# The attention's bias rows are made and written out ahead of the first feature tile

**Profiler page.** The page is one execution under the profiler, slowest core; times in us unless marked ns, Lnnn a source line. Parts: engine busy times, 40 slices in busy tenths (PEclk is TensorE's granted clock), DMA queues, the critical chain, the costliest instruction groups (busy, mean ns, idle before and its releaser), DMA issues. The chain is left out here.

```text
span 1310.5 us, 23308 instructions
## 1 busy us (share of the span) xinstructions
PE 1211.2 (92%) x8623; PEld 913.4 (70%) x8623; DVE 761.4 (58%) x1366; ACT 580.9 (44%) x1048; POOL 196.0 (15%) x270
## 2 busy tenths in 40 slices
PE   5999999994899999999999868799999999999996
PEld 4568999994566776767767635567776667656885
DVE  2323555451746648658567328577777677765564
ACT  3322223420433443444344312677777677774332
POOL 1000000001011211211112000222332223210110
PEclk9999999997998999999999988899999999999999
DMA  6212325325520320311302129489999999962651
GB/s 211 83 54 66 97 84 150 101 62 104 179 71 2 101 84 16 100 52 48 100 7 77 49 68 384 167 303 364 379 362 383 367 378 365 356 238 99 222 180 65
DMA packets 92075, 215.51 MB, mean 164 GB/s; under 512 B 14955, under 2 KB 57659, under 8 KB 79086
## 3 DMA queue, kind: packets, MB, share of 16 engines
q1 hardware_dynamic: 74206, 171.91, 38.1%
q10 hardware_dynamic: 8320, 26.07, 5.4%
q0 software_dynamic: 9504, 16.93, 3.4%
HBM read 183.33 MB, written 45.68 MB: 175 GB/s over the span
## 5 line engine op out<-in xcount | busy, mean ns | idle before, releaser
L1829 DVE SCALAR_TENSOR_TENSOR expert_parts<-expert_weights,lasting,expert_parts 128x512 fp32r<-128x512 f32 x264 | 181.7, 747 | 47.1 <-ACT expert_parts L1821 30.3
L795 PE MATMUL psum<-split_parts 128*128 128x344 f32 x1224 | 196.6, 321 | 0.0
L1773 PE MATMUL psum<-expert_parts,row_parts 128*128 128x512 f32 x792 | 192.5, 399 | 4.2 <-DVE row_parts L1802 3.8
L795 PEld LDWEIGHTS psum<-split_parts 128*128 128x128 f32 x1224 | 193.8, 188 | 1.1 <-issue 0.6
L1821 ACT ACTIVATE expert_parts<-expert_weights,lasting 128x512 fp32r<-128x512 f32 x264 | 173.1, 713 | 29.0 <-DMA expert_weights<-in_w_up 16.4
L1773 PEld LDWEIGHTS psum<-expert_parts,row_parts 128*128 128x128 f32 x792 | 148.5, 191 | 35.8 <-DVE row_parts L1802 4.0
L1791 PE MATMUL psum<-expert_weights,experts 128*128 128x512 f32 x264 | 119.2, 594 | 3.6 <-DMA expert_weights<-in_w_down 2.5
L1445 PE MATMUL psum<-mix 128*128 128x512 f32 x256 | 121.1, 618 | 0.7 <-ACT mix L1311 0.7
L1496 PEld LDWEIGHTS psum<-mix 64*64 64x64 f32 x2560 | 85.4, 135 | 41.8 <-issue 41.5
L1496 PE MATMUL psum<-mix 64*64 64x64 f32 x2560 | 96.4, 222 | 14.6 <-DVE mix L1148 8.6
L1006 POOL TENSOR_TENSOR mix<-mix,lasting 128x8 f32<-128x8 f32 (+2 forms) x33 | 44.0, 1343 | 318.1 <-DVE mix L1104 243.3
(11 more groups left out here) (393 smaller groups left out, 1745.3 us busy)
## 6 DMA issues: line engine op xcount, KB each, us to landing
expert_weights<-in_w_gate SPq DMA_DIRECT2D x33, 1024.0 KB, 10.2
expert_weights<-in_w_up SPq DMA_DIRECT2D x33, 1024.0 KB, 22.0
expert_weights<-in_w_down SPq DMA_DIRECT2D x33, 1024.0 KB, 15.5
project<-in_w_in SPq DMA_DIRECT2D x18, 512.0 KB, 5.0
expert_weights<-ye_d SPq DMA_DIRECT2D x16, 512.0 KB, 5.8
conv_out_d<-project ACTq DMA_DIRECT2D x12, 512.0 KB, 3.1
mix<-conv_out_d SPq DMA_DIRECT2D x8, 768.0 KB, 7.5
until_mixed<-in_x_prompt SPq DMA_DIRECT2D x8, 512.0 KB, 4.9
```

Source lines behind the costliest of these rows:

```text
L795: mm = nc.tensor.matmul(thirds(u)[:, b], w[:, u, k, :], x[:, k, b * TB:(b + 1) * TB], start=(i == 0 and k == 0), stop=(i == 2 and k == KD ...
L1773: mm = nc.tensor.matmul(bank(2 + s.v), x[s.v][:, k, :], w[:, k], start=(k == 0 and i == 0), stop=(k == KD - 1 and i == 2))
L1829: mm = nc.vector.scalar_tensor_tensor(wguL[:, k].rearrange("p (i n) -> p i n", i=2), wgu[s.u][:, :, k], g_ffn[:, k:k + 1], wguH[:, k].bitc ...
```

**Starting point.**

- median of 3 runs: 1,308.56 us
- the profiled execution: 1,312.34 us, span 1,310.5 us
- TensorE matmul busy: 1,211.2 us (92% of the span)
- VectorE, ScalarE, GpSimd busy: 761.4, 580.9, 196.0 us
- granted TensorE clock, mean: 0.969
- SyncE's queue q1: 171.91 MB, 38.1% of 16 engines
- ScalarE's queue q10: 26.07 MB, 5.4%
- loads of input weights (512 KB): 5.0 us from issue to landing, median

**Task.**

```python
def head_bias(dist, rel_bias):               # rel_bias (32 buckets, 8 heads)
    b = rel_bias[t5_bucket(dist)].astype(jnp.float32)
    b = jnp.moveaxis(b, -1, 0)
    return b.reshape((ATT_KV_HEADS, GQA) + dist.shape)

def attn_prompt(q, k, v, rel_bias, att_sink):
    ...
    qi = jnp.arange(ATT_BLOCK)[:, None]
    kj = jnp.arange(2 * ATT_BLOCK)[None, :]
    dist = qi + ATT_BLOCK - kj
    ...
    s = jnp.einsum('bnqkgd,bnjkd->bnkgqj', qb, kk) * (HEAD_DIM ** -0.5) + head_bias(dist, rel_bias)
```

**Patch.** The load of the bias table moves to the small loads at the start, the matmul and the copy of the bias rows go behind the transposes just ahead of feature tile 0 (the copy from ScalarE to VectorE), and SyncE issues the write to DRAM between the weight loads of tiles 1 and 2. It waits for it and issues the four reads of the shifted rows behind the weight loads of tile 11. In the block of the last tiles their matmul, copy, write, wait and reads are gone.

```diff
--- before.py
+++ after.py
@@ -322,6 +322,7 @@
                 sp.dma_start(cst[:, P:], I["cst"][:, P:C_END]).then_inc(S("cst"), 16)
                 sp.dma_start(strow[0:24, :], I["state_conv"][0].rearrange("b j c -> (b j) c")).then_inc(S("small"), 16)
                 sp.dma_start(cwrow[0:48, :], I["conv_w"][0].rearrange("j (f c) -> (j f) c", c=P)).then_inc(S("small"), 16)
+                sp.dma_start(relb[0:32, :], I["rel_bias"]).then_inc(S("small"), 16)
                 with sp.Fori(1, 4) as n:
                     for u in range(2):
                         load_x(n, u, 2 * n + u)
@@ -334,11 +335,18 @@
 
                 for u in range(2):
                     load_w(0, u, D_Q + u * P)
+                sp.wait_ge(S("brow"), 1)
+                sp.dma_start(bias_d, bm(brow[0:AH], P)).then_inc(S("bias_out"), 16)
                 with sp.Fori(1, FT_DN // 2) as n:
                     for u in range(2):
                         load_w(n, u, D_Q + (2 * n + u) * P)
+                sp.wait_ge(S("bias_out"), 16)
+
+                skew = bias_d.rearrange("h p m -> h (p m)")[:, P - 1:P - 1 + P * (3 * P - 1)].rearrange("h (p m) -> p h m", m=3 * P - 1)
+                for g in range(2):
+                    for a in range(2):
+                        sp.dma_start(biasS[:, 4 * g + 2 * a:4 * g + 2 * a + 2], skew[:, 4 * g + a:4 * g + a + 3:2, 0:2 * P]).then_inc(L("biasS"), 16)
                 sp.dma_start(kc, I["cache_k"][0].rearrange("b t h d -> t b (h d)")).then_inc(L("kc"), 16)
-                sp.dma_start(relb[0:32, :], I["rel_bias"]).then_inc(L("kc"), 16)
                 sp.dma_start(sinkN, I["att_sink"][0].partition_broadcast(P)).then_inc(L("kc"), 16)
                 for b in range(DEC):
                     sp.dma_start(sinkR[b * AH:(b + 1) * AH], I["att_sink"][0].unsqueeze(1)).then_inc(L("kc"), 16)
@@ -387,15 +395,6 @@
                 sp.dma_start(O["cache_k_prompt"][0, 0].rearrange("t h d -> t (h d)"), cwrow).then_inc(S("o1"), 16)
                 sp.wait_ge(S("krow"), 2)
                 sp.dma_start(O["cache_k_sample"][0, :, P - 1].rearrange("b h d -> b (h d)"), knew[0:DEC]).then_inc(S("o1"), 16)
-
-                sp.wait_ge(S("brow"), 1)
-                sp.dma_start(bias_d, bm(brow[0:AH], P)).then_inc(S("bias_out"), 16)
-                sp.wait_ge(S("bias_out"), 16)
-
-                skew = bias_d.rearrange("h p m -> h (p m)")[:, P - 1:P - 1 + P * (3 * P - 1)].rearrange("h (p m) -> p h m", m=3 * P - 1)
-                for g in range(2):
-                    for a in range(2):
-                        sp.dma_start(biasS[:, 4 * g + 2 * a:4 * g + 2 * a + 2], skew[:, 4 * g + a:4 * g + a + 3:2, 0:2 * P]).then_inc(L("biasS"), 16)
                 sp.wait_ge(S("S1"), 1)
                 for a in range(2):
                     sp.dma_start(state_rows(O["state_S_sample"], a), S0[a * PR:(a + 1) * PR]).then_inc(L("states_out"), 16)
@@ -456,6 +455,7 @@
                     v.wait_ge(S(f"wfH{u}"), n + 1)
                     nc.vector.tensor_tensor(wfL[:, u], wf[:, u], wfH[:, u].bitcast(F32), ALU.subtract).then_inc(S(f"wfL{u}"), 1)
 
+                nc.vector.memset(relb[32:33, :], -BIG).then_inc(S("relb"), 1)
                 v.wait_ge(S("gains"), 96)
                 nc.vector.tensor_copy(even_odd(dtB), dtN.rearrange("p (f a) -> p a f", a=2)).then_inc(S("dtB"), 1)
                 def pair(n, cols0, cols1):
@@ -479,6 +479,7 @@
                 v.wait_ge(S("st_psum"), 1)
                 nc.vector.tensor_copy(stT, bank(6)[:, 0:24 * FT_DN].rearrange("p (f c) -> p f c", c=24)).then_inc(S("stT"), 1)
                 nc.vector.tensor_copy(cwT, bank(7)[:, 0:48].rearrange("p (j f) -> p f j", f=FT_DN)).then_inc(S("stT"), 1)
+                nc.vector.tensor_copy(brow[0:AH], bank(7)[0:AH, P:4 * P]).then_inc(S("brow"), 1)
                 v.wait_ge(S("stT"), 2)
 
                 def conv(n, u, ft):
@@ -538,9 +539,10 @@
                     ins.then_inc(S("dve_decode"), 1)
                     v.wait_ge(S("dve_decode"), tick[0])
 
-                chain(nc.vector.memset(relb[32:33, :], -BIG))
-                v.wait_ge(L("kc"), 16 * (3 + DEC))
-                nc.vector.tensor_copy(relr[0:33], bm(relb[0:33], DEC)).then_inc(S("relr"), 1)
+                v.wait_ge(L("kc"), 16 * (2 + DEC))
+                v.wait_ge(S("small"), 48)
+                v.wait_ge(S("relb"), 1)
+                nc.vector.tensor_copy(relr[0:33], bm(relb[0:33], DEC))
                 nc.vector.tensor_copy(sinkB.rearrange("p (g a f) -> p g a f", g=2, a=2), sinkN.rearrange("p (g f a) -> p g a f", g=2, a=2))
 
                 v.wait_ge(S("qk_in"), 32)
@@ -723,8 +725,6 @@
                 nc.scalar.activation(kcT[:, :, 0], kf[:, P + SEQ:], ACT.Copy).then_inc(S("kcT"), 1)
                 attention_out(2)
                 weights_high(8, 0)
-                act.wait_ge(S("bias_ps"), 1)
-                nc.scalar.activation(brow[0:AH], bank(6)[0:AH, 0:3 * P], ACT.Copy).then_inc(S("brow"), 1)
                 act.wait_ge(S("bg"), 32)
                 nc.scalar.activation(egD, gD, ACT.Exp).then_inc(S("egD"), 1)
                 attention_out(3)
@@ -772,11 +772,14 @@
                     pair(n)
                 project(4, 0)
 
-                pe.wait_ge(S("small"), 32)
+                pe.wait_ge(S("small"), 48)
+                pe.wait_ge(S("relb"), 1)
+                pe.wait_ge(S("cst"), 16)
                 pe.wait_ge(S("tok_out1"), 4)
                 for f in range(FT_DN):
                     nc.tensor.transpose(bank(6)[:, 24 * f:24 * f + 24], strow[0:24, f * P:(f + 1) * P], ident[0:24, 0:24])
-                nc.tensor.transpose(bank(7)[:, 0:48], cwrow[0:48, :], ident[0:48, 0:48]).then_inc(S("st_psum"), 1)
+                nc.tensor.transpose(bank(7)[:, 0:48], cwrow[0:48, :], ident[0:48, 0:48])
+                nc.tensor.matmul(bank(7)[0:AH, P:4 * P], relb[0:33, :], cst[0:33, C_HOT:C_HOT + 3 * P], start=True, stop=True).then_inc(S("st_psum"), 1)
 
                 pe.wait_ge(S("hnL0"), 5)
                 pe.wait_ge(S("hnL1"), 4)
@@ -855,30 +858,25 @@
                 def cached_keys():
                     pe.wait_ge(S("ksw"), 3)
                     pe.wait_ge(S("krow"), 2)
-                    pe.wait_ge(L("kc"), 16 * (3 + DEC))
+                    pe.wait_ge(L("kc"), 16 * (2 + DEC))
                     for b in range(DEC):
                         mm = nc.tensor.transpose(flat(6, 2)[:, b * P:(b + 1) * P], kc[:, b, :], ident)
                     mm.then_inc(S("kcT_ps"), 1)
 
-                def bias_rows():
+                def state_products():
                     pe.wait_ge(S("kcT"), 1)
-                    pe.wait_ge(S("relr"), 1)
-                    nc.tensor.matmul(bank(6)[0:AH, 0:3 * P], relb[0:33, :], cst[0:33, C_HOT:C_HOT + 3 * P], start=True, stop=True).then_inc(S("bias_ps"), 1)
-
-                def state_products():
                     pe.wait_ge(S("kqS"), 1)
                     both = kqS.rearrange("p i e -> p (i e)")
                     nc.tensor.matmul(bank(7)[:, 0:2 * HD], ident, both, start=True, stop=False)
                     nc.tensor.matmul(bank(7)[:, 0:2 * HD], swap, both, start=False, stop=True).then_inc(S("kqS_ps"), 1)
 
                 def turn_decode():
-                    pe.wait_ge(S("brow"), 1)
                     pe.wait_ge(S("o_dn"), 1)
                     nc.tensor.transpose(bank(6)[:, 0:PR], o2[0:PR].rearrange("p i e -> p (i e)"), ident[0:PR, 0:PR]).then_inc(S("odT"), 1)
 
                 features(6, 0, True, (None, None, conv_queries_keys))
                 features(6, 1, True, (conv_values_first_tails, other_tails, first_keys))
-                features(7, 0, True, (last_keys, cached_keys, bias_rows))
+                features(7, 0, True, (last_keys, cached_keys))
                 features(7, 1, True, (None, state_products))
                 features(8, 0, True, (None, turn_decode))
```

**Forecast.** TensorE was taken to set the pace in the feature stage, with SyncE's bias write holding its end. Losses of 19 + 1 less a gain of 16 made it about 4 us slower: 1,311.5 us, range 1,294 to 1,317 us.

**Effect.** New time over old: 1.0043, so close to no change.

The changed kernel takes 1,314.51 us (median of 18 runs, 1,305.96 to 1,324.82) against 1,309.07 us for the kernel before (18 runs, 1,302.80 to 1,314.72). The ratio is 1.0043, 95% interval 1.0024 to 1.0063: slower by 0.43%, some 5.6 us. The forecast was 1,311.5 us, within 1,294 to 1,317 us.

What follows compares the result with a forecast made beforehand.

Steps and rivals of the forecast that it cites:

- The stage boundary waits for the write: End of feature stage: the 34.2 us bias write holds the next stage; moving it starts that at 310.2, not 324.4: 14 us gained.
- The idle time at the boundary is then too short for the clock to fall: Start of the next stage: no fall to half clock, and its first load not behind other transfers: about 2 us more gained.
- The write lands at 140.7 us: Third feature tile: its weights land some 2.5 us after the write, it starts at about 146, not 128.5 us: 17 us idle.
- a queue that serves in order: SyncE's queue: if served in order, the third and fourth tiles' weight loads wait behind the write, which lands at about 140.7 us.
- The strongest way to the other side: Weight packets pass between the write's, no tile waits, about 1,293 us; chance of faster by over 0.5% given as 0.28.
- Half a clock for 3.7 us after the gap costs 1.8 us: Third feature tile, after its 17 us idle: TensorE at half clock for some 3.7 us, 1.8 us lost.
- The sum, 19 + 1 - 16: Whole kernel: 19 us lost at the third tile, moved matmul and copy below 1, 16 gained at the boundary: about 4 us slower.

**Why the prediction was right in the time, and where its steps failed.**

The main cause: the bias write, 1,536 KB from 8 partitions, takes about 34 us in either place (34.2 us before; after, it is issued at 107.20 us and over at about 141 us), and half of the 16 transfer engines serve it. Before, it held up the end of the stage; after, it holds up the weights of the third feature tile. TensorE's gap at the boundary shrinks from 17.54 to 2.87 us, and a new one of 16.54 us opens among the features. With the write put behind the third and fourth tile's loads instead of ahead of them, and nothing else of the changed kernel touched, that gap is gone and the kernel takes 1,298.9 us, ratio 0.9915 (0.9884 to 0.9946) to the kernel before; with the write issued twice in its place the gap is 48.97 us and the kernel takes 1,350.8 us.

- *The stage boundary waits for the write; the next stage will start 2.3 us after ScalarE's last copy.* Right: the copy ends at 326.91 us and the first matmul starts at 328.71 us, 1.8 us later. 14.7 us were saved where 14 were forecast.
- *The idle time at the boundary is then too short for the clock to fall, and the first load of the next stage is freer: 2 us more.* This step failed: nothing was gained. The granted clock fell to 0.50 (1.2 GHz) all the same and came back after 332 us, as the windows after show. The first load did come sooner: before, TensorE waited 1.50 us for it, after, it did not. Yet from the first matmul of the second stage to a later one (the first of line 1588, of 1586 after) 31.3 us passed before and 31.2 us after. Nor is a clock that stays up worth anything there: with the write on ScalarE's queue and SyncE's loads held until the bias rows were made, the gap at the boundary was 2.87 us too, the clock stayed at 1.00 from 323 to 342 us, and the same stretch took 31.8 us. TensorE was busy for 13.28 of the first 19 us, so it is not what that stretch waits for; what is was not traced. First the windows after, then that run's, then TensorE's wait for the load before and the same matmul after:

```profile
328.00:329.00 1.00, 0.29 (x2) 0.32 (x2) 0.00 (x0) 0.00 (x0) 0.31 (x1) 0.87 0.00 0
329.00:330.00 1.00, 1.00 (x6) 0.85 (x7) 0.00 (x0) 0.00 (x0) 0.94 (x1) 0.50 0.03 8
...
332.00:333.00 1.00, 1.00 (x9) 0.67 (x6) 0.93 (x9) 0.00 (x0) 0.00 (x0) 0.92 1.21 359
```

```profile
323.00:342.00 19.00, 13.28 (x78) 7.37 (x78) 14.38 (x43) 6.30 (x20) 6.48 (x6) 1.00 0.87 289
```

```profile
332.04 1.09 PE L1538 MATMUL psum<-lasting,mix 128*128 128x128 f32 x8 [1.50 <-DMA mix<-conv_out_d]
```

```profile
334.62 1.04 PE L1536 MATMUL psum<-lasting,mix 128*128 128x128 f32 x8
```

- *The write lands at 140.7 us, the third tile's weights 2.5 us later, the tile starts at about 146 us, 17 us idle.* Right within 0.5 us: weights at 143.29 us, start at 145.66 us, 16.54 us idle.
- *The reason: a queue that serves in order.* Only in part. On the engines that the write uses nothing of the loads passed it from 122 to 135 us, while half of each load passed on the other engines. But without the order the wait is still there: with the write on ScalarE's queue and the loads issued at the same moment as in the changed kernel, the tile waited 11.97 us, and the kernel took 1,311.1 us, ratio 1.0009 (0.9980 to 1.0037). What holds the loads is first of all the engines that both use. The strongest way to the other side, that the packets of the weights pass between those of the write and no tile waits, came true in neither: on the one queue none passed on the shared engines, and on two queues they passed at 16 GB/s, too slowly.
- *Half a clock for 3.7 us after the gap costs 1.8 us.* Mis-sized: the clock stayed at 0.50 from the tile's start at 145.66 us to about 151 us, 5.6 us. The tile's result was ready, and ScalarE's copy of it began, at 159.86 us, so it took 14.2 us; before, it took 11.4 us (128.51 to 139.91 us). That is 2.8 us.
- *The sum, 19 + 1 - 16.* It comes out as 16.5 of gap + 2.8 of clock + 0.6 for the later start of the features (106.04 instead of 105.43 us), less 0.9 for the tiles behind the third, which took 166.0 instead of 166.9 us without the matmul of the bias rows: 19.0 us later at the end of the features. Less 14.7 at the boundary this leaves the 4.3 us by which the second stage starts late. That the forecast 4 us is so near is in part luck: the cost was put 1.0 us too high and the gain 1.3 us too high. The forecast of 1,311.5 us also stands 1 us below what the sum gives (1,308.6 + 4). The medians differ by 5.4 us and the two profiled spans by 3.2 us; the rest of either to 4.3 us lies in later stages, which vary from run to run by more, and is not explained.

Why half of the engines: the Trainium skill, page "DMA: Bandwidth & Descriptors", section "Why a DMA increments its semaphore by 16 and not by 1", says that a transfer is split over the largest number of engines up to 16 that divides the outermost size (other than 1) of both its sides. For 8 rows of heads that gives 8 engines, and for 128 partitions 16. The trace agrees: 0.44 of 16 engines busy under the write, and 261 KB, half of each load, able to pass it. The same page, section "Issuing engines are not separate DMA queues", says that transfers of all issuing engines run on the same 16. The run with the write on the other queue agrees: it took only 4.6 of 16.5 us away.

**What to carry to other kernels.**

Moving the long transfer off the barrier paid here only once nothing that was needed soon stood behind it. So look for the next transfer that the critical engine needs, and let it go first. Another issuing queue was hardly a way around it (4.6 of 16.5 us), as both use the same engines. Whether the write would be shorter if it were laid out to use all 16 engines was not run. The order of two lines made the difference here between 0.4% slower and 0.85% faster.

**What the runs showed of the hardware.**

- A write of 1,536 KB from 8 partitions ran at 49 GB/s (DMA share 0.44 of 16) and took 34.2 us; a load of 512 KB into 128 partitions took 5.0 us.
- Right behind that write SyncE itself was held at the issue of the next loads, 10.14 and 16.05 us instead of 0.56 us, and at the issue of a second such write 10.46 us. With the write on the other queue the two issues took 4.1 us together, and 18 us into the write, on its own queue, a load was issued in 0.61 us.
- Beside the write a load on the other queue got 16 GB/s on the shared engines, one packet of 0.5 KB for nearly each of 1.5 KB (543 to 562), and none for the first 6 us after the free halves had passed (48 GB/s from 115 to 121 us).
- The granted clock fell even for an idle time of 2.87 us at the boundary, 2.9 us after the last matmul; with the write behind the loads, at the same idle time, it fell 4.4 us after it, when the second stage had begun; in three other runs with that idle time (write on the other queue, with and without SyncE's wait, and write twice) it stayed at 1.00 over the first 19 us of the second stage. In the gap of 16.54 us it fell 5.1 us after the last matmul, and at the long boundary before 4.1 us after. An idle time alone does not tell when it falls.
